# Stick-breaking attention inside a hybrid decoder layer: score products of two heads on the two row halves of TensorE

## The chip, the cores and the metric

One core of one Trainium2 chip runs the whole program. The metric is the device time of one execution in microseconds (us); lower is better. An execution is given with its profile's span, which is a little shorter than the device time.

## The reference, cut to what matters

One decoder layer on 512 tokens of width 1024: RMS norm, one wide projection, two mixers (stick-breaking attention with 8 heads of 64, and a gated linear recurrence), a merge, then a mixture of 16 experts, an embedding branch and a last norm. The change is in the attention:

```python
z = jnp.einsum('bhqd,bhkd->bhqk', q_blk, k).astype(jnp.float32) * scale
causal = key_pos[None, :] < q_pos[:, None]
log_not = jnp.where(causal, jax.nn.log_sigmoid(-z), 0.0)
suffix = lax.cumsum(log_not, axis=3, reverse=True) - log_not
w = jnp.where(causal, jnp.exp(jax.nn.log_sigmoid(z) + suffix), 0.0)
return jnp.einsum('bhqk,bhkd->bhqd', w.astype(v.dtype), v)
```

So the weight of key s for query t is sigmoid(z) at s times the product of sigmoid(-z) over the keys between s and t.

## The kernel before, in words

Everything is fp32 kept as two parts: hi, rounded to what TensorE reads in one pass, and lo, the rest. A product is three products (hi with hi, hi with lo, lo with hi), written by the helper mm3 (L1644 to L1646). Weights come in chunks of 1 MB, 128 x 2048: SyncE loads a chunk into a raw slot (L678), ScalarE writes its hi part (hi_part, L888), VectorE its lo part (lo_part, L1201), and TensorE reads both. There are three slots for the split parts, and four for raw chunks before the experts. A load waits for the lo_part of the chunk that last had its slot. Chunks 0 to 17 are columns of w_in, 18 and 19 w_rnn_o, 20 and 21 w_attn_o, 22 to 25 w_out.

The order of the front of the layer is a list, JOBS, that every engine walks. After the projections and the recurrence, each head h has these jobs:

- ("z", h): scores. TensorE makes 4 query tiles of 128 with 128, 256, 384 or 512 keys each, three products per tile, into banks 2 to 4 (L1748 to L1750). A head has 64 features, so the products use 64 of the 128 rows: rows 0 to 63 for even heads, 64 to 127 for odd ones. ScalarE writes beta = sigmoid(z) and rest = sigmoid(-z) (L1004, L1005), GpSimd masks the diagonal blocks of beta (L796), VectorE runs a backward multiplying scan of rest into left (L1329), the recurrence of the title, and multiplies beta by left shifted by one column (L1340). left has one column more per tile, set to one by four memsets (L1320).
- ("wT", h): ten transposes of beta into banks 5 to 7 (L1760), evicted as wT_hi by ScalarE (L1013) and wT_lo by VectorE (L1349).
- ("pv", h): weights times v, 12 products into bank 0 or 1 (mm3), evicted as o_hi (L1026) and o_lo (L1356).
- ("g", m): the fillers, 24 products each of a gate projection, which need none of this. ScalarE evicts them through a sigmoid and sends them to memory (L985, L987).

For one head the order is z, filler, pv of the head before, filler, wT. pv, fillers and projections take banks 0 and 1 in turn. After four heads q, k and v of the next four are projected. After the last head come the products of the recurrent branch (yr), pv of the last head, the attention output (ya), the gates' reload from memory (L1020) and the merge on VectorE.

Of the kernel before, what the change touches and what calls it, by code (L numbers as in the profile page):

```python
# [19 lines left out]
ALU = mybir.AluOpType  # L20
# [8 lines left out]
P = 128  # L29
# [25 lines left out]
def trunk(nc, x, p, norm_mix, w_in, conv_w, conv_b, w_rg_a, b_rg_a, w_rg_x, b_rg_x, rg_lambda,  # L55
# [61 lines left out]
    raw_slot = [c % RAW_SLOTS if c < C_MORE else slot_order[(c - C_MORE) % MORE_SLOTS] for c in range(C_END)]  # L117
# [74 lines left out]
    def add_z(h):  # L192

        for b in range(3):
            banks.take(("z", h, b), 2 + b)
        JOBS.append(("z", h))

    def add_wT(h):

        for b in range(3):  # L200
            banks.take(("wT", h, b), 5 + b)
        JOBS.append(("wT", h))

    fillers = [("g", m) for m in range(2 * KD)]
    for g in range(2):
        if g == 1:
            for b in range(2):
                add(("q", g, b))
            add(("pv", H // 2 - 1))
            for kind in ("k", "v"):  # L210
                for b in range(2):
                    add((kind, g, b))
        for h in range(4 * g, 4 * g + 4):
            add_z(h)
            add(fillers.pop(0))
            if h % 4 > 0:
                add(("pv", h - 1))
            add(fillers.pop(0))
            add_wT(h)
    for m in range(KD // 2):  # L220
        add(("yr", m))
    add(("pv", H - 1))
# [57 lines left out]
    with ExitStack() as ctx:  # L280
# [110 lines left out]
        left_at = {i: z_at[i] + n for n, i in enumerate(sorted(range(T), key=lambda i: z_at[i]))}  # L391
        wT_hi = at("wT_hi", [P, W5], RT + 15 * KB + 32, F32R)
        wT_lo = at("wT_lo", [P, W5], RT + 20 * KB + 32, F32R)
# [126 lines left out]
        ones_set = sem("left_ones_set")  # L520
# [139 lines left out]
        def _(sp):  # L660
# [4 lines left out]
            def load(c, it, src):  # L665

                s = raw_slot[c]
                if raw_nth[c] > 1 or not isinstance(it, int) or it > 0:

                    first = isinstance(it, int) and it == 0 and c < C_MORE + RAW_SLOTS  # L670
                    last = c - (RAW_SLOTS if first else MORE_SLOTS)
# [78 lines left out]
        def _(pool):  # L750
# [28 lines left out]
            for job in JOBS:  # L779
# [10 lines left out]
                elif job[0] == "z":  # L790

                    for b in range(3):
                        wait_read(pool, ("z", job[1], b))
                        for i, _ in Z_IN[b]:
                            d = beta[:, z_at[i] + P * i:z_at[i] + P * i + P]
                            pool.affine_select(out=d, in_=d, compare_op=ALU.is_gt, fill=0.0, base=0,  # L796
                                               pattern=[[-1, P]], channel_multiplier=1).then_inc(beta_masked, 1)
# [81 lines left out]
        def _(act):  # L879
# [38 lines left out]
            for job in JOBS:  # L918
# [46 lines left out]
                elif kind in ("q", "k", "v"):  # L965
# [5 lines left out]
                    if g == 1:  # L971
# [3 lines left out]
                        else:  # L975
                            wait_full(act, ("wT", H // 2 - 1, 2))
# [12 lines left out]
                elif kind == "yr":  # L989
                    m = job[1]  # L990
                    b = wait_full(act, job)
                    if m == 0:
                        wait_full(act, ("z", H - 1, 2))
                    act.activation(yr[:, m, :], b[:], copy).then_inc(free_of(job), 1)
                elif kind == "z":
                    h = job[1]
                    if h == 0:
                        act.wait_ge(rg_done, RB)
                    else:
                        wait_full(act, ("wT", h - 1, 2))  # L1000
                    for b in range(3):
                        zb = wait_full(act, ("z", h, b))
                        cols = slice(HALF * b, HALF * b + FILL[b])
                        act.activation(beta[:, cols], zb[:, 0:FILL[b]], ACT.Sigmoid)  # L1004
                        act.activation(rest[:, cols], zb[:, 0:FILL[b]], ACT.Sigmoid, scale=-1.0)\  # L1005
                            .then_inc(free_of(("z", h, b)), 1)
                elif kind == "wT":
                    h = job[1]
                    if h > 0:
                        wait_full(act, ("pv", h - 1))  # L1010
# [1047 lines left out]
```

## Time and profile before

| what | value |
| --- | --- |
| three timed runs | 762.39, 766.06, 767.1 us |
| their median | 766.06 us |
| the profiled execution | 761.03 us |
| its span | 759.3 us |
| mean granted TensorE clock | 0.966 |
| PE (TensorE) busy | 712.4 us, 94% |
| DVE (VectorE) busy | 530.7 us, 70% |
| ACT (ScalarE) busy | 418.2 us, 55% |
| POOL (GpSimd) busy | 96.5 us, 13% |

Rows of the trace name an engine, a line of the kernel, an operation, the tile written and those read. "128x512 f32" is partitions by elements. A time in brackets is the idle time before an instruction and what ended it. PEld is the load of TensorE's stationary operand, which overlaps its products. Ends of products are modelled; the pace is read from start to start. PEclk of 1.00 is 2.4 GHz, and the lower level is 1.2 GHz.

### The profile page before, as it was taken

The page shows a single profiled execution, that of the slowest core. Times are in us where ns is not written, and L with a number is a line of the kernel's source. Part 1 is how long each engine was busy: PE and PEld are TensorE (multiplying, and loading weights), DVE is VectorE, ACT ScalarE, POOL GpSimd, SP SyncE. Part 2 cuts the span into 40 slices and gives each one's busy share as a digit, 9 for nine tenths or more (in the row PEclk, how much of TensorE's full clock was granted, in tenths as well). Part 3 has the DMA queues.
Part 4 walks back from the last instruction along what each step waited for, and adds up shares of the span by engine and source line. Part 5 has one row for each costly group of instructions (what it writes and reads, how often), then busy time and mean ns, then how long its engine had stood idle before and what let it go on. Part 6 is the DMA issues. An engine that isn't in the chain of part 4 may idle for free.

```text
span 759.3 us, 9670 instructions
## 1 busy us (share of the span) xinstructions
PE 712.4 (94%) x3423; PEld 596.9 (79%) x3423; DVE 530.7 (70%) x593; ACT 418.2 (55%) x455; POOL 96.5 (13%) x129
## 2 busy tenths in 40 slices
PE   5999999999999999999479999999999999968994
PEld 5778878888888888888468888888888888857783
DVE  5859495652554436745569999999999999966625
ACT  7483835533243442132247778787777878752713
POOL 3040411100111141000140000000000000004101
PEclk9999999999999999999579999999999999988998
DMA  8831324223133284443448999999999999787002
GB/s 243 276 112 55 113 68 153 84 86 110 56 99 136 85 293 137 152 162 129 168 138 326 401 411 402 421 417 415 419 417 404 420 413 412 305 322 259 1 1 111
DMA packets 57186, 173.33 MB, mean 228 GB/s; under 512 B 8096, under 2 KB 27072, under 8 KB 44736
## 3 DMA queue, kind: packets, MB, share of 16 engines
q1 hardware_dynamic: 47872, 146.67, 50.8%
q10 hardware_dynamic: 5824, 13.63, 4.9%
q0 software_dynamic: 3456, 12.58, 4.6%
q8 instruction: 20, 0.33, 0.2%
q14 instruction: 14, 0.11, 0.1%
HBM read 156.10 MB, written 16.78 MB: 228 GB/s over the span
## 4 chain that ended last, share of the span: by engine, by line
PE 80%; DVE 9%; DMA 4%; ACT 3%; issue 3%; POOL 1%; SPq 0%; POOLq 0%; DVEq 0%; ACTq 0%
PE bank L1644 24%; PE bank L1646 24%; PE bank L1645 24%; PE bank L1880 2%; DVE wlo L1201 1%; DVE xc L1274 1%; PE bank L1760 1%; DMA raw<-in_w_in_dram 1%; PE bank L1914 1%; PE bank L1748 1%; DMA yg<-expert_out_scratch,slot_i 1%; DMA h_scratch<-h 1%; PE bank L1804 1%; ACT whi L888 1%; PE bank L1749 1%
## 5 line engine op out<-in xcount | busy, mean ns | idle before, releaser
L1201 DVE TENSOR_TENSOR wlo<-raw,whi 128x2048 fp32r<-128x2048 f32 x126 | 288.1, 2297 | 62.9 <-ACT whi L888 54.5
L888 ACT ACTIVATE whi<-raw 128x2048 fp32r<-128x2048 f32 x126 | 242.4, 1924 | 79.5 <-PE bank L1646 73.4
L1644 PE MATMUL bank<-whi,XT_hi 128*128 128x512 f32 x256 | 103.8, 405 | 1.7 <-DVE XT_lo L1500 1.5
L1644 PE MATMUL bank<-hT_hi,whi 128*128 128x512 f32 x256 | 101.9, 398 | 1.3 <-DVE hT_lo L1224 1.3
L1646 PE MATMUL bank<-whi,XT_lo 128*128 128x512 f32 x256 | 100.9, 394 | 0.0
L1645 PE MATMUL bank<-wlo,XT_hi 128*128 128x512 f32 x256 | 100.8, 394 | 0.0
L1646 PE MATMUL bank<-hT_hi,wlo 128*128 128x512 f32 x256 | 100.5, 393 | 0.0
L1645 PE MATMUL bank<-hT_lo,whi 128*128 128x512 f32 x256 | 100.4, 392 | 0.0
L1644 PEld LDWEIGHTS bank<-hT_hi,whi 128*128 128x128 f32 x256 | 48.5, 189 | 12.5 <-issue 1.9
L1644 PEld LDWEIGHTS bank<-whi,XT_hi 128*128 128x128 f32 x256 | 48.9, 191 | 11.6 <-DVE XT_lo L1500 1.9
L1646 PEld LDWEIGHTS bank<-whi,XT_lo 128*128 128x128 f32 x256 | 48.6, 190 | 10.7
L1646 PEld LDWEIGHTS bank<-hT_hi,wlo 128*128 128x128 f32 x256 | 48.5, 189 | 10.4
L1645 PEld LDWEIGHTS bank<-wlo,XT_hi 128*128 128x128 f32 x256 | 48.8, 190 | 9.2
L1645 PEld LDWEIGHTS bank<-hT_lo,whi 128*128 128x128 f32 x256 | 48.4, 189 | 9.6
L1644 PE MATMUL bank<-whi,heT_hi 128*128 128x512 f32 x128 | 51.2, 400 | 1.5 <-DVE heT_lo L1547 1.5
L1645 PE MATMUL bank<-wlo,heT_hi 128*128 128x512 f32 x128 | 51.0, 398 | 0.0
L1646 PE MATMUL bank<-whi,heT_lo 128*128 128x512 f32 x128 | 50.9, 398 | 0.0
L1349 DVE TENSOR_TENSOR wT_lo<-bank,wT_hi 128x512 fp32r<-128x512 f32 (+1 forms) x24 | 13.0, 595 | 44.6 <-ACT wT_hi L1013 44.6
L985 ACT ACTIVATE stage<-bank 128x512 f32<-128x512 f32 x16 | 9.6, 602 | 54.8 <-PE bank L1646 54.8
L796 POOL TENSOR_SCALAR_AFFINE_SELECT beta<-beta 128x128 f32<-128x128 f32 x32 | 16.3, 531 | 151.0 <-ACT rest L1005 151.0
L825 POOL COPY idx_now<-token_of 128x1 int32<-128x1 int32 x14 | 9.2, 659 | 198.7 <-PE bank L1880 192.1
L1644 PEld LDWEIGHTS bank<-whi,heT_hi 128*128 128x128 f32 x128 | 24.7, 193 | 7.0 <-DVE heT_lo L1547 1.7
(265 smaller groups left out, 1250.0 us busy)
## 6 DMA issues: line engine op xcount, KB each, us to landing
raw<-in_w_exp_gate_dram SPq DMA_DIRECT2D x32, 1024.0 KB, 10.5
raw<-in_w_exp_up_dram SPq DMA_DIRECT2D x32, 1024.0 KB, 9.0
raw<-in_w_exp_down_dram SPq DMA_DIRECT2D x32, 1024.0 KB, 9.9
raw<-in_w_in_dram SPq DMA_DIRECT2D x17, 1024.0 KB, 5.3
expert_out_scratch<-Y SPq DMA_DIRECT2D x16, 512.0 KB, 5.8
gates_scratch<-stage ACTq DMA_DIRECT2D x16, 256.0 KB, 2.0
raw<-in_w_out_dram SPq DMA_DIRECT2D x4, 1024.0 KB, 5.1
raw<-in_w_ple_gate_dram SPq DMA_DIRECT2D x4, 1024.0 KB, 11.5
```

The costliest lines, as they stand in the source:

```text
L796: pool.affine_select(out=d, in_=d, compare_op=ALU.is_gt, fill=0.0, base=0, pattern=[[-1, P]], channel_multiplier=1).then_inc(beta_masked, 1)
L825: pool.tensor_copy(idx_now[par][:], token_of[:, 4 * e + 8:4 * e + 9]).then_inc(index_ready, 1)
L888: act.activation(whi[c % SPLIT_SLOTS][:], raw[raw_slot[c]][:], copy).then_inc(hi_ready, 1)
L985: act.activation(stage[s][:], b[:], ACT.Sigmoid).then_inc(free_of(job), 1)
L1201: dve.tensor_tensor(wlo[c % SPLIT_SLOTS][:], raw[raw_slot[c]][:], whi[c % SPLIT_SLOTS][:].bitcast(F32), ALU.subtract).then_inc(lo_ready, 1)
L1274: step(dve.scalar_tensor_tensor(out=xc[s][:], in0=xrp[s][:, j:j + S], scalar=taps[j], in1=xc[s][:], op0=ALU.mult, op1=ALU.add))
L1349: dve.tensor_tensor(wT_lo[:, cols], wb[:, 0:FILL[b]], wT_hi[:, cols].bitcast(F32), ALU.subtract).then_inc(free_of(("wT", h, b)), 1)
L1644: pe.matmul(dst, lhs[0], rhs[0], start=first, stop=False)
L1645: pe.matmul(dst, lhs[0], rhs[1], start=False, stop=False)
L1646: return pe.matmul(dst, lhs[1], rhs[0], start=False, stop=last)
L1748: pe.matmul(zt, q[0], k[0], start=True, stop=False, skip_group_check=True)
L1880: ins = pe.transpose(b[:, P * k:P * k + P], X[par][:, 4 * a + k::KD], ident[:])
```

## The change

Jobs z and wT are made for a pair of heads. Banks 2 to 4 hold the first head, banks 5 to 7 the second, for scores and for transposes alike. In z each of the twelve products is issued for the first head and right behind it for the second, so that products alternate between rows 0 to 63 and 64 to 127. beta, rest, wT_hi and wT_lo get a second set; room for it is made by writing the scan over rest (left is gone, with its memsets) and by giving raw slots 2 and 3 away: chunks 4 to 21 use slots 0 and 1 alone, and the first w_out chunk waits for the last pv job. The order of a pair is z, filler, pv, filler, pv, filler, wT, filler in the second pair of each group of four heads; in the first pair it has no pv. The last pair has two fillers ahead of wT and none behind.

On TensorE, the first rows of a z job before (x2 is two instructions in a row):

```order
L1748 MATMUL bank<-k_hi,q_hi 128x512
L1749 MATMUL bank<-k_lo,q_hi 128x512
L1750 MATMUL bank<-k_hi,q_lo 128x512
L1748 MATMUL bank<-k_hi,q_hi 128x384
L1749 MATMUL bank<-k_lo,q_hi 128x384
```

and in the changed kernel:

```order
L1755 MATMUL bank<-k_hi,q_hi 128x512 x2
L1755 MATMUL bank<-k_lo,q_hi 128x512 x2
L1755 MATMUL bank<-k_hi,q_lo 128x512 x2
L1755 MATMUL bank<-k_hi,q_hi 128x384 x2
L1755 MATMUL bank<-k_lo,q_hi 128x384 x2
```

The number of products is the same; each now stands beside that of the other head.

On VectorE, from the scores of one head to the eviction of its pv job, before (wlo is a lo_part):

```order
L1329 SCALAR_TENSOR_TENSOR left<-rest,unseen 128x512
L1329 SCALAR_TENSOR_TENSOR left<-rest,unseen 128x384
L1329 SCALAR_TENSOR_TENSOR left<-rest,unseen 128x128
L1329 SCALAR_TENSOR_TENSOR left<-rest,unseen 128x256
L1340 TENSOR_TENSOR beta<-beta,left 128x512
L1340 TENSOR_TENSOR beta<-beta,left 128x384
L1340 TENSOR_TENSOR beta<-beta,left 128x128
L1340 TENSOR_TENSOR beta<-beta,left 128x256
L1201 TENSOR_TENSOR wlo_60<-raw_52,whi_57 128x2048
L1356 TENSOR_TENSOR o_lo<-bank,o_hi 64x512
```

and in the changed kernel, from the second head of a pair on (the first head's eight rows, with rest_131 and beta_129, stand ahead of these):

```order
L1339 SCALAR_TENSOR_TENSOR rest_132<-rest_132,unseen 128x384
L1339 SCALAR_TENSOR_TENSOR rest_132<-rest_132,unseen 128x128
L1339 SCALAR_TENSOR_TENSOR rest_132<-rest_132,unseen 128x256
L1348 TENSOR_TENSOR beta_130<-beta_130,rest_132 128x511
L1348 TENSOR_TENSOR beta_130<-beta_130,rest_132 128x383
L1348 TENSOR_TENSOR beta_130<-beta_130,rest_132 128x127
L1348 TENSOR_TENSOR beta_130<-beta_130,rest_132 128x255
L1217 TENSOR_TENSOR wlo_60<-raw_50,whi_57 128x2048
L1365 TENSOR_TENSOR o_lo<-bank,o_hi 64x512 x2
L1217 TENSOR_TENSOR wlo_58<-raw_49,whi_55 128x2048
```

The lo_part and the two evictions of pv now wait in the queue behind sixteen rows of a pair, not behind eight.

```diff
-    raw_slot = [c % RAW_SLOTS if c < C_MORE else slot_order[(c - C_MORE) % MORE_SLOTS] for c in range(C_END)]
+    C_RNN, C_ATT = chunk_of["ro", 0], chunk_of["ao", 0]
+    raw_slot = [c % 2 if RAW_SLOTS <= c < C_RNN else (c - C_RNN) % 2 if C_RNN <= c < C_ATT
+                else (c - C_RNN - 2) % RAW_SLOTS if C_ATT <= c < C_MORE
+                else c % RAW_SLOTS if c < C_MORE else slot_order[(c - C_MORE) % MORE_SLOTS] for c in range(C_END)]
+    prev_in_slot = [max([b for b in range(c) if raw_slot[b] == raw_slot[c]], default=None) for c in range(C_END)]
...
+        for s in range(2):
+            for b in range(3):
+                banks.take(("z", pr, s, b), 2 + 3 * s + b)
...
-        for h in range(4 * g, 4 * g + 4):
-            add_z(h)
+        for pr in range(2 * g, 2 * g + 2):
+            add_z(pr)
+            for s in range(2):
+                add(fillers.pop(0))
+                if pr % 2 > 0:
+                    add(("pv", 2 * pr - 2 + s))
             add(fillers.pop(0))
-            if h % 4 > 0:
-                add(("pv", h - 1))
-            add(fillers.pop(0))
-            add_wT(h)
+            if pr == PAIRS - 1:
+                add(fillers.pop(0))
+            add_wT(pr)
+            if pr < PAIRS - 1:
+                add(fillers.pop(0))
...
-        beta = at("beta", [P, W5], RT)
-        rest = at("rest", [P, W5], RT + 5 * KB)
-        left = at("left", [P, W5 + T], RT + 10 * KB)
+        beta = [at("beta0", [P, W5], RT), at("beta1", [P, W5], RAW0 + 16 * KB)]
+        rest = [at(f"rest{s}", [P, W5], RT + 5 * KB + 5 * KB * s) for s in range(2)]
+        wT_hi = [at(f"wT_hi{s}", [P, W5], RT + 15 * KB + 5 * KB * s, F32R) for s in range(2)]
+        wT_lo = [at(f"wT_lo{s}", [P, W5], RAW0 + 21 * KB + 5 * KB * s, F32R) for s in range(2)]
...
+                if c == C_ATT + 2:
+                    wait_full(sp, ("pv", H - 1))
...
-                            dve.tensor_tensor_scan(left[:, left_at[i]:left_at[i] + w][:, ::-1],
-                                                   rest[:, z_at[i]:z_at[i] + w][:, ::-1],
-                                                   unseen[:, HALF - w:][:, ::-1], 1.0,
-                                                   ALU.mult, ALU.max).then_inc(left_ready, 1)
+                                left = rest[s][:, z_at[i]:z_at[i] + w][:, ::-1]
+                                dve.tensor_tensor_scan(left, left, unseen[:, HALF - w:][:, ::-1], 1.0,
+                                                       ALU.mult, ALU.max).then_inc(left_ready, 1)
...
-                            pe.matmul(zt, q[0], k[0], start=True, stop=False, skip_group_check=True)
-                            pe.matmul(zt, q[0], k[1], start=False, stop=False, skip_group_check=True)
-                            ins = pe.matmul(zt, q[1], k[0], start=False, stop=True, skip_group_check=True)
-                        ins.then_inc(full_of(("z", h, b)), 1)
+                            zt = [t[:, col:col + seen[i]] for t in zb]
+                            for n, (qt, kt) in enumerate(((q_hi, k_hi), (q_hi, k_lo), (q_lo, k_hi))):
+                                ins = [pe.matmul(zt[s], qt[heads[s], lp, P * i:P * i + P], kt[heads[s], lp, 0:seen[i]],
+                                                 start=(n == 0), stop=(n == 2), skip_group_check=True)
+                                       for s in range(2)]
+                        for s in range(2):
+                            ins[s].then_inc(full_of(("z", pr, s, b)), 1)
```

## Rows read from the trace of the kernel before

**Rows 1.** The page, part 4: shares of the chain that ended last.

```profile
PE 80%; DVE 9%; DMA 4%; ACT 3%; issue 3%; POOL 1%; SPq 0%; POOLq 0%; DVEq 0%; ACTq 0%
```

**Rows 2.** Stretches of the attention: engines' busy time, granted clock, DMA share.

```profile
core 0: us, PE busy (x) PEld busy (x) DVE busy (x) ACT busy (x) POOL busy (x), PEclk, DMA share, GB/s
100.60:200.66 100.06, 98.38 (x520) 84.32 (x521) 53.18 (x72) 40.24 (x62) 8.14 (x16) 1.00 0.28 95
200.66:289.02 88.36, 88.36 (x424) 73.93 (x425) 41.91 (x54) 37.87 (x61) 18.30 (x23) 0.98 0.42 143
```

**Rows 3.** The eight score stretches, 2.07 to 2.13 us each: sum and mean.

```profile
sum 16.86, PE 16.86 PEld 14.61 DVE 10.14 ACT 14.46 POOL 0.00; mean PE 2.11 PEld 1.83 DVE 1.27 ACT 1.81 POOL 0.00
```

**Rows 4.** TensorE in order of time: score job of head 1.

```profile
114.89 0.49 PE L1748 MATMUL bank<-k_hi,q_hi 64*128 64x512 f32 x1
115.22 0.39 PE L1749 MATMUL bank<-k_lo,q_hi 64*128 64x512 f32 x1
115.46 0.39 PE L1750 MATMUL bank<-k_hi,q_lo 64*128 64x512 f32 x1
...
116.40 0.27 PE L1750 MATMUL bank<-k_hi,q_lo 64*128 64x128 f32 x1
116.51 0.33 PE L1748 MATMUL bank<-k_hi,q_hi 64*128 64x256 f32 x1
116.68 0.28 PE L1749 MATMUL bank<-k_lo,q_hi 64*128 64x256 f32 x1
116.80 0.28 PE L1750 MATMUL bank<-k_hi,q_lo 64*128 64x256 f32 x1
117.01 0.50 PE L1644 MATMUL bank<-hT_hi,whi 128*128 128x512 f32 x1
```

**Rows 5.** Weight loads of the same job, in order of time.

```profile
116.23 0.18 PEld L1749 LDWEIGHTS bank<-k_lo,q_hi 64*128 64x128 f32 x1
116.34 0.19 PEld L1750 LDWEIGHTS bank<-k_hi,q_lo 64*128 64x128 f32 x1
```

**Rows 6.** VectorE in order of time, around the scores of head 2.

```profile
131.92 1.62 DVE L1349 TENSOR_TENSOR wT_lo<-bank,wT_hi 128x512 fp32r<-128x512 f32 x3 [5.90 <-ACT wT_hi L1013]
133.67 3.22 DVE L1329 TENSOR_TENSOR_SCAN left<-rest,unseen 128x512 f32<-128x512 f32 x4
136.82 1.66 DVE L1340 TENSOR_TENSOR beta<-beta,left 128x512 f32<-128x512 f32 x4
138.41 2.28 DVE L1201 TENSOR_TENSOR wlo<-raw,whi 128x2048 fp32r<-128x2048 f32 x1
141.60 0.70 DVE L1356 TENSOR_TENSOR o_lo<-bank,o_hi 64x512 fp32r<-64x512 f32 x1 [0.91 <-ACT o_hi L1026]
```

**Rows 7.** ScalarE and VectorE behind the score job that starts at 200.66.

```profile
201.69 0.60 ACT L1004 ACTIVATE beta<-bank 128x512 f32<-128x512 f32 x1 [2.07 <-PE bank L1750]
...
204.14 1.95 ACT L888 ACTIVATE whi<-raw 128x2048 fp32r<-128x2048 f32 x1
...
202.87 3.22 DVE L1329 TENSOR_TENSOR_SCAN left<-rest,unseen 128x512 f32<-128x512 f32 x4 [2.46 <-ACT rest L1005]
```

**Rows 8.** TensorE's waits (total us, times, longest), and the stretch behind the second.

```profile
PE bank L1748 <- DVE v_lo L1310: 3.4, 2, 1.7
...
202.74:206.50 3.76, 3.76 (x11) 2.98 (x11) 3.63 (x5) 3.35 (x6) 2.03 (x4) 0.55 0.00 0
```

**Rows 9.** TensorE: first products of a pv job and of the filler behind.

```profile
122.58 0.40 PE L1644 MATMUL bank<-wT_hi,v_hi 128*128 128x512 f32 x1
124.45 0.44 PE L1644 MATMUL bank<-hT_hi,whi 128*128 128x512 f32 x1
```

**Rows 10.** Chunk 6's lo part, chunk 8's hi part; DMA issues, us to landing.

```profile
74.64 2.29 DVE L1201 TENSOR_TENSOR wlo<-raw,whi 128x2048 fp32r<-128x2048 f32 x1
...
89.08 1.90 ACT L888 ACTIVATE whi<-raw 128x2048 fp32r<-128x2048 f32 x1
...
raw<-in_w_in_dram SPq DMA_DIRECT2D x17, 1024.0 KB, 5.3
...
gate_a<-gates_scratch ACTq DMA_DIRECT2D x1, 2048.0 KB, 17.3
```

More of the change, by code:

```diff
@@ L190, in trunk, with add_z, add_wT @@
     add_rec(3)
[L192 to L202, printed above, removed]
+    PAIRS = H // 2
+    def add_z(pr):
+        for s in range(2):
+            for b in range(3):
+                banks.take(("z", pr, s, b), 2 + 3 * s + b)
+        JOBS.append(("z", pr))
+    def add_wT(pr):
+        for s in range(2):
+            for b in range(3):
+                banks.take(("wT", pr, s, b), 2 + 3 * s + b)
+        JOBS.append(("wT", pr))
     fillers = [("g", m) for m in range(2 * KD)]
@@ L208, in trunk @@
                 add(("q", g, b))
-            add(("pv", H // 2 - 1))
+            for h in range(H // 2 - 2, H // 2):
+                add(("pv", h))
             for kind in ("k", "v"):
@@ L668, in load @@
                 if raw_nth[c] > 1 or not isinstance(it, int) or it > 0:
-                    first = isinstance(it, int) and it == 0 and c < C_MORE + RAW_SLOTS
-                    last = c - (RAW_SLOTS if first else MORE_SLOTS)
+                    last = prev_in_slot[c] if isinstance(it, int) and it == 0 else c - MORE_SLOTS
                     sp.wait_ge(lo_ready, last + 1 + PER_IT * it)
@@ L790, in _ @@
                 elif job[0] == "z":
[L792 to L797, printed above, removed]
+                    for s in range(2):
+                        for b in range(3):
+                            wait_read(pool, ("z", job[1], s, b))
+                            for i, _ in Z_IN[b]:
+                                d = beta[s][:, z_at[i] + P * i:z_at[i] + P * i + P]
+                                pool.affine_select(out=d, in_=d, compare_op=ALU.is_gt, fill=0.0, base=0,
+                                                   pattern=[[-1, P]], channel_multiplier=1).then_inc(beta_masked, 1)
             pool.wait_ge(gates_in[1], 16)
@@ L1001, in _ @@
[L1001 to L1006, printed above, removed]
[L1007 to L1015 removed]
+                        wait_full(act, ("wT", pr - 1, 1, 2))
@@ new lines, in _ @@
+                    for s in range(2):
+                        for b in range(3):
+                            zb = wait_full(act, ("z", pr, s, b))
+                            cols = slice(HALF * b, HALF * b + FILL[b])
+                            act.activation(beta[s][:, cols], zb[:, 0:FILL[b]], ACT.Sigmoid)
+                            act.activation(rest[s][:, cols], zb[:, 0:FILL[b]], ACT.Sigmoid, scale=-1.0)\
+                                .then_inc(free_of(("z", pr, s, b)), 1)
+                elif kind == "wT":
+                    pr = job[1]
+                    if pr > 0:
+                        wait_full(act, ("pv", 2 * pr - 1))
+                    for s in range(2):
+                        for b in range(3):
+                            wb = wait_full(act, ("wT", pr, s, b))
+                            act.activation(wT_hi[s][:, HALF * b:HALF * b + FILL[b]], wb[:, 0:FILL[b]], copy)\
+                                .then_inc(wT_hi_ready, 1)
+                    if pr == PAIRS - 1:
@@ L1342, in _ @@
[L1342 to L1350 removed]
+                    pr = job[1]
@@ L1731, in _ @@
                 elif kind == "z":
[L1734 to L1737 removed]
+                    pr = job[1]
+                    g, lp = pr // 2, pr % 2
+                    if lp == 0:
                         for key in ("q", "k", "v"):
```

110 lines of the change are left out of this document (45 added, 65 removed).

## The prediction

> **What bounds the kernel now.** I read the chain that ended last first, then the stretches, and last the order of time on each engine. TensorE holds 80% of the chain [rows 1], so the question is where it waits, and what it does in the stretch that the change touches. Attention with its filler products runs from 100.60 to 289.02 us. TensorE is busy 98.38 of the first 100.06 us there and 88.36 of the other 88.36 [rows 2]. The missing 1.7 us is its wait for v_lo ahead of a group's first score job (z); that wait occurs twice, 3.4 us in all [rows 8], and the change leaves it. So this stretch is TensorE's own work in a row. A microsecond taken out of its instructions moves all that follows, and delay on VectorE or ScalarE costs nothing until TensorE has to wait.
>
> The score jobs hold 16.86 us of that in eight stretches, 2.11 each [rows 3]. After 289 us nothing changes but the start: those stages are released by what the attention leaves, so a gain is carried to the end.
>
> **The change part by part.**
>
> *Score products.* Twelve products per head become twelve couples, one on rows 0 to 63, one on rows 64 to 127, with a bank each. In one head's job [rows 4] the pace is 0.23 us for 512 columns (115.22 to 115.46), 0.12 for 256 (116.68 to 116.80) and 0.11 for 128 (116.40 to 116.51). Half as many columns should take half the time, and 128 don't: something other than columns sets 0.11. The weight loads [rows 5] follow each other at the same 0.11 (116.23 to 116.34), so I take 0.11 as the pace of a load. A job also loses 0.10 on entry (the first product takes 0.33, not 0.23), 0.09 on leaving (116.80 to 117.01 for one of 256 columns) and 0.05 ahead of the third bank (116.51 to 116.68).
>
> The trace shows no two halves at work together, so the couple is bounded from both sides:
> - Columns side by side and loads side by side: a pair of heads takes what one takes, 2.11 us. Saved: 4 x 2.11 = 8.4 us.
> - Columns side by side, loads one after the other at 0.11: a couple of 512 columns takes 0.23 (two loads, 0.22, just fit), each narrower one 0.22. Sum: 3 x 0.23 + 9 x 0.22 = 2.67, and 0.24 around it: 2.9. Before it was 2 x 2.11 = 4.22; saved 1.3 x 4 = 5.3 us.
> - No overlap: only the passages between kinds of job go, 0.24 x 4 = 1.0 us saved.
> - Below nothing: if every change of half cost the 0.10 of a passage, 23 changes would make a pair 2.3 - 0.24 = 2.1 us longer, 8.2 us in all.
>
> I take the second. The rows nearest to a couple show loads that never came closer than 0.11, also when their product was short; that columns can run beside each other has only the separate halves and banks for it. The Trainium skill, TensorE: Matmul & The Clock Gate, Part 3 (Packing small matmuls), says that products on different row groups run together and that loads overlap products of another group; its four 32-row tiles at 512 columns gave 3.07 times, not 4. By its span model a pair would cost about one head's job, which is the first case; no run here shows it yet.
>
> *Transposes and pv.* The same 80 transposes and 96 products. Twenty transposes now stand together, and one filler follows them, so that the banks 2 to 7, now shared by scores and transposes, are free for the next pair: VectorE's evictions, the later ones, take 1.6 us a head [rows 6] and begin about 2 us after the first transpose, so end at 5.3; the next score job comes at 2.4 + 5.5 = 7.9. Cost nothing; without the filler 2.9 us a pair.
>
> *VectorE.* Per head 3.15 us of scans and 1.6 of products [rows 6], unchanged (the product is one column narrower, the scan writes over its input). Four memsets and their wait go (0.1 us, beside TensorE's work). What changes is that both heads stand in one block ahead of everything else in its queue. From the start of a score job VectorE begins 2.2 us later [rows 7] (TensorE's start is 200.66), 2.4 when a gate tile is evicted first. Block 2 x 4.74 gives 11.9, lo_part 2.2 gives 14.1, then the o_lo of the pair's first pv job 0.7: 14.8. TensorE asks for that bank at its second pv job: 2.9 + 5.6 + 1.9 + 5.5 = 15.9 us after the same start (a filler is 117.01 to 122.58, a pv job 122.58 to 124.45) [rows 4, 9]. It holds with 1.1 us to spare, in pairs 1 and 3. In the other pairs the first reader is the transpose: weights of the second head ready at 11.9, asked for at 2.9 + 3 x 5.5 = 19.4. In the very first pair everything starts at VectorE's 106.8 and ends at 116.3, asked for at 120.1. So no wait. The Trainium skill, TensorEngine Tiling (Array Packing), Performance Considerations, warns that faster packed products leave the emptying of PSUM as the bound. By that rule the gain would shrink to what these 1.1 us allow; the rows say that it doesn't come into play, with little room.
>
> *ScalarE.* Twelve sigmoids in one block, 4.9 us instead of 2.45 [rows 7], then a split of 1.9 and the gate tile, evicted at about 8.6 us; its bank is asked for at 10.4 us (pairs 1 and 3) or 14.0. In the first pair, where ScalarE starts at 105.6, it is 113.1 against 114.6. No wait.
>
> *Loads.* With two slots a load of w_in waits for the lo_part two chunks back instead of four. The tightest case is chunk 8: its slot is free at 76.93, the transfer takes 5.3, so it is there at 82.2; ScalarE takes it at 89.08 [rows 10]. In the attention a chunk lasts 11 us and more, so there is more room. The first two w_out chunks wait for the last pv job: issued at about 273 instead of 242 and 259. Behind them in SP's queue stand only the later w_out chunks. They meet the gate reload (17.3 us for gate_a), and the first lands by 284 at worst; ScalarE wants it when the last yr product is done, 289.02 - 5.3 = 283.7. If it were 3 us late, the product chain on VectorE behind it would be too, but TensorE has 22 us of ya products and then 11 us of half-sums before it needs the last merged tile. Cost nothing.
>
> *Sum.* The profiled execution took 761.03 us. 761.0 - 5.3 = 755.7. It lies below all three timed runs (762.39 to 767.1, median 766.06), and the mean of the four is 764.1. From the mean the forecast is 758.8, from the median 760.8. I give 760.
>
> **The rivals.**
> - *B, loads side by side too:* a pair at 2.1 us, 8.4 saved: 757. For it: the halves have their own rows for the weights. Against: 0.11 between any two loads so far. 27%.
> - *C, no overlap:* 1 us saved, 764. For it: TensorE starts products in order, and the halves might share what brings the columns. Against: both read rows that the other doesn't. 14%.
> - *D, VectorE becomes the wait:* the scan in place, read and written backwards over one tile, is slower. Spare are 1.1 us in pairs 1 and 3, so it decides from 0.6 us more per head on. At twice the time (3.15 us more per head) the second pv job waits 6.3 - 1.1 = 5.2 us in two pairs, and in the first pair the transposes wait 116.3 + 6.3 - 121.3 = 1.3: 11.7 us lost against 5.3 gained, 6.4 slower: 772. Against: products in place take no longer than others, 1.6 us for four. 6%.
> - *E, the 0.10 at every change of half:* 8 slower, 774. Nothing speaks for it but that the price of a passage exists. 3%.
> - *Beside all of them, the clock:* after the second wait for v_lo the granted clock was 0.55 for 3.8 us, so mostly 1.2 GHz; before it the engine had idled 1.7 us and done one score job. Products there took 0.43 us instead of 0.23, 1.6 us lost. The same wait ahead of 100.60 cost no clock (1.00 over the first stretch) [rows 2, 8]. It can go either way: plus or minus 1.6.
>
> **How the numbers follow.** The forecast itself has 50%, B 27, C 14, D 6, E 3. The range reaches from B with the clock regained (764.1 - 8.4 - 1.6 = 754) to C and a little of D, 768; 753.5 to 768. About 1% (7.7 us) is what a measurement of this kernel can tell from no change. Faster by more: B in most cases, and a tenth of the forecast's: 27%. Slower by more: E and some of D, 6%. The rest, 67%, within 1%.
>
> **What would show it.** The score stretches: 2.9 us per pair for the forecast, 2.1 for B, 4.0 for C; in the order of time, starts of a couple close together and then a gap of 0.22 at every width. VectorE's scans still 3.15 us for four and no idle time of TensorE that ends with o_lo (D otherwise). No idle time of ScalarE ahead of a split that ends with a transfer. I would be wrong if the stretch from the first score job to the first ya product (188.4 us before) became shorter by less than 3 or more than 7 us, or if the time saved there came back before the end.

## The result, and the profile after

| | before | changed |
| --- | --- | --- |
| median of the timed runs | 765.7 us (5 runs, 762.35 to 767.1) | 751.26 us (5 runs, 749.41 to 752.72) |
| ratio to before, 95% interval | 1 | 0.9836 (0.9809 to 0.9864) |
| the profiled execution | 761.03 us | 752.46 us |
| its span, mean granted clock | 759.3 us, 0.966 | 750.5 us, 0.966 |

The changed kernel is 1.6% faster. The forecast was 760.0 us with a range down to 753.5: the direction was right, the size was not.

The stretches of the changed kernel, in the columns of [rows 2]: first the score jobs of the four pairs, which answer to [rows 3], then what stands behind the first of them, then the whole stretch from the first score job to the first ya product, and what is behind it.

```profile
101.12:104.37 3.25, 3.25 (x24) 2.96 (x25) 3.11 (x5) 1.28 (x1) 0.00 (x0) 0.61 0.02 5
128.96:131.08 2.12, 2.12 (x25) 1.85 (x24) 0.00 (x0) 1.55 (x3) 0.00 (x0) 1.00 0.26 98
198.10:200.23 2.13, 2.13 (x24) 1.98 (x24) 0.00 (x0) 1.10 (x3) 0.00 (x0) 1.00 0.04 8
224.46:226.59 2.13, 2.13 (x26) 1.86 (x25) 0.00 (x0) 1.56 (x3) 0.00 (x0) 1.00 0.26 99
...
104.37:106.80 2.43, 2.43 (x11) 2.06 (x10) 1.54 (x3) 0.78 (x2) 0.00 (x0) 0.82 0.00 0
...
101.12:280.16 179.04, 177.25 (x944) 151.54 (x945) 94.60 (x122) 78.25 (x123) 30.73 (x39) 0.99 0.39 132
280.16:750.50 470.34, 435.61 (x2039) 362.83 (x2037) 366.75 (x361) 279.27 (x253) 45.69 (x60) 0.95 0.73 288
```

And the same two stretches of the kernel before:

```profile
100.60:289.02 188.42, 186.74 (x944) 158.25 (x945) 95.09 (x126) 78.11 (x123) 26.44 (x39) 0.99 0.35 118
289.02:759.30 470.28, 435.82 (x2039) 362.80 (x2037) 366.80 (x361) 279.27 (x253) 45.74 (x60) 0.95 0.73 287
```

Three things are to be seen. A pair of heads takes 2.12 to 2.13 us, and one head alone took 2.11: two heads now cost what one did. (The first pair took 3.25 at a granted clock of 0.61, so mostly at 1.2 GHz. More on that below.) The stretch from the first score job to the first ya product became 9.4 us shorter, on the same 944 products. And what stands behind it took 470.3 us in both kernels: all of the gain is carried to the end, and none is made there. The profiled spans differ by 8.8 us, since the stretch also begins 0.5 us later.

TensorE in order of time in the second pair's job: its first products and two of its narrowest. They answer to the rows of one head's job in [rows 4]:

```profile
128.96 0.50 PE L1755 MATMUL bank<-k_hi,q_hi 64*128 64x512 f32 x2
129.30 0.40 PE L1755 MATMUL bank<-k_lo,q_hi 64*128 64x512 f32 x2
129.53 0.39 PE L1755 MATMUL bank<-k_hi,q_lo 64*128 64x512 f32 x2
...
130.35 0.28 PE L1755 MATMUL bank<-k_lo,q_hi 64*128 64x128 f32 x2
130.46 0.28 PE L1755 MATMUL bank<-k_hi,q_lo 64*128 64x128 f32 x2
```

and its weight loads, which answer to [rows 5]:

```profile
130.29 0.20 PEld L1755 LDWEIGHTS bank<-k_lo,q_hi 64*128 64x128 f32 x2
130.40 0.20 PEld L1755 LDWEIGHTS bank<-k_hi,q_lo 64*128 64x128 f32 x2
```

Each row holds two instructions, one per head, that started together. Couples follow at 0.23 us for 512 columns and 0.11 for 128, which is the pace that single products had before. The loads come in twos as well, each two 0.11 behind the last. So 0.11 is the pace of loads within one half of the rows, and the other half keeps the same pace beside it. The Trainium skill, TensorE: Matmul & The Clock Gate, Part 3 (Packing small matmuls), has loads overlap products of another row group and a pack last about as long as one product; this trace agrees, 2.12 against 2.11.

What else the prediction leaned on: VectorE in order of time, through both heads of the same pair (one head's scans and products, then the other's; compare [rows 6]).

```profile
131.25 3.11 DVE L1339 TENSOR_TENSOR_SCAN rest<-rest,unseen 128x512 f32<-128x512 f32 x4 [5.00 <-ACT rest L1020]
134.28 1.99 DVE L1348 TENSOR_TENSOR beta<-beta,rest 128x511 f32<-128x511 f32 x4
136.20 3.05 DVE L1339 TENSOR_TENSOR_SCAN rest<-rest,unseen 128x512 f32<-128x512 f32 x4
139.17 1.66 DVE L1348 TENSOR_TENSOR beta<-beta,rest 128x511 f32<-128x511 f32 x4
140.75 2.28 DVE L1217 TENSOR_TENSOR wlo<-raw,whi 128x2048 fp32r<-128x2048 f32 x1
142.95 0.68 DVE L1365 TENSOR_TENSOR o_lo<-bank,o_hi 64x512 fp32r<-64x512 f32 x1
```

The scans in place took 3.11 and 3.05 us for four, against 3.22 before. The first o_lo of the pair ends at 143.63, 14.7 us behind the start of the score job (14.8 was forecast). TensorE's second pv job starts here:

```profile
144.02 0.39 PE L1653 MATMUL bank<-wT_hi,v_hi 128*128 128x512 f32 x1
```

It had no wait, but 0.4 us to spare and not 1.1, since TensorE arrives 15.1 us behind that start and not 15.9: the score job is 0.8 shorter than forecast. And of TensorE's waits the one on which the change has no hold is still there, as in [rows 8]:

```profile
PE bank L1755 <- DVE v_lo L1326: 3.7, 2, 1.9
```

The loads gave no wait either. SyncE issues the first w_out chunks at 269.46, and ScalarE's split of the first begins at 280.86 without idle time that a transfer ended:

```profile
269.46 0.92 SPq L691 DMA_DIRECT2D raw<-in_w_out_dram  x2
...
280.86 1.91 ACT L902 ACTIVATE whi<-raw 128x2048 fp32r<-128x2048 f32 x1
```

### The profile page after: what moved, and what is told of

Same layout as the page of the kernel before. It is cut to its first block, busy times and chain, and to the rows that moved or that the text cites. A ratio compares the mean times of both kernels' runs of the same rounds, so it can differ in the third digit from the quotient of the medians.

```text
span 750.5 us, 9663 instructions
## 1 busy us (share of the span) xinstructions
PE 703.4 (94%) x3423; PEld 590.8 (79%) x3423; DVE 530.4 (71%) x589; ACT 418.4 (56%) x455; POOL 100.8 (13%) x129
## 4 chain that ended last, share of the span: by engine, by line
PE 80%; DVE 9%; DMA 4%; ACT 3%; issue 3%; POOL 1%; SPq 0%; POOLq 0%; DVEq 0%; ACTq 0%
PE bank L1653 25%; PE bank L1655 24%; PE bank L1654 24%; PE bank L1889 2%; DVE wlo L1217 1%; PE bank L1755 1%; DVE xc L1290 1%; PE bank L1769 1%; DMA raw<-in_w_in_dram 1%; PE bank L1923 1%; DMA yg<-expert_out_scratch,slot_i 1%; PE bank L1813 1%; DMA h_scratch<-h 1%; ACT whi L902 1%; ACT hT_hi L921 1%
## 5 line engine op out<-in xcount | busy, mean ns | idle before, releaser
L1653 PEld LDWEIGHTS bank<-whi,XT_hi 128*128 128x128 f32 x256 | 48.9, 191 | 11.6 <-DVE XT_lo L1509 1.9
L810 POOL TENSOR_SCALAR_AFFINE_SELECT beta<-beta 128x128 f32<-128x128 f32 x32 | 20.6, 681 | 124.0 <-ACT rest L1020 124.0
L1339 DVE TENSOR_TENSOR_SCAN rest<-rest,unseen 128x512 f32<-128x512 f32 (+3 forms) x32 | 24.7, 829 | 13.6 <-ACT rest L1020 13.6
```

The costliest lines, as they stand in the source:

```text
L1339: dve.tensor_tensor_scan(left, left, unseen[:, HALF - w:][:, ::-1], 1.0, ALU.mult, ALU.max).then_inc(left_ready, 1)
L1653: pe.matmul(dst, lhs[0], rhs[0], start=first, stop=False)
```

## How the runs are read: work, and time at 1.2 GHz

Every run lists its span and its mean granted clock. With two levels, 1.2 and 2.4 GHz, the time at the lower one is span x 2 x (1 - clock). TensorE's work takes twice as long there, so half of that time is what the clock costs, at most (waits cost the same at either level), and span less that half is what is left for work and waits. Runs of one kernel scatter (standard deviation) by some 2 us in span, but by less in this remainder, 0.9 for before and 0.8 for the changed kernel (up to 1.6 for others), so small effects are read from it. Means over the timed runs listed with their clock, those of the result (changed) and of the experiments:

| kernel | runs | span | at 1.2 GHz | remainder |
| --- | --- | --- | --- | --- |
| before | 57 | 761.9 | 54.3 | 734.7 |
| changed | 10 | 749.7 | 48.1 | 725.7 |
| e1, no alternation | 12 | 759.5 | 56.3 | 731.3 |
| e2, two slots alone | 12 | 761.7 | 52.4 | 735.5 |
| e3 and e7, filler before scores | 12 | 748.5 | 52.9 | 722.1 |
| e4, before with filler first | 12 | 761.1 | 54.3 | 733.9 |
| e5, both on one half | 12 | 763.6 | 61.7 | 732.7 |
| e6, triples | 4 | 749.1 | 46.4 | 725.9 |
| e8, changed, v waited late | 5 | 747.1 | 46.9 | 723.6 |
| e9, before, v waited late | 6 | 755.7 | 47.9 | 731.8 |
| e10, no alternation, v waited late | 4 | 751.2 | 46.6 | 727.9 |

The standard error of the time at 1.2 GHz is 0.5 us for before, 1.3 for changed and 0.9 to 2.5 us for the others. From before to changed the mean span fell by 12.2 us: 9.0 in the remainder, and 3.1 as half of 6.2 us less at 1.2 GHz (6.2 with a standard error of 1.4).

## The experiments

**a0: the changed kernel again,** beside the first experiments, with nothing edited.

> The changed kernel once more, as the common measure for this call. The two profiles differ by 8.8 us of span (759.3 and 750.5), the medians by 14.4 (765.7 and 751.3). If the profile shows the whole gain and the kernel before was merely caught in a good execution, the clocks and spans of the runs before scatter from 759 to 765 and the changed one's from 747 to 751, and this call again gives 12 to 15 us between medians. If the 14 us came from the chip of that call, this one gives about 9.

Measured: 751.52 us, ratio 0.9851 (0.9828 to 0.9875), 11.6 us under the median of before. That lies between the two cases expected; the gain repeats.

**e1: pairs, but no alternation.** The twelve products of the first head, then the twelve of the second; order of jobs, slots and VectorE's block stay as changed.

```diff
-                    for b in range(3):
-                        zb = [wait_free(pe, ("z", pr, s, b)) for s in range(2)]
...
+                    for s in range(2):
+                        for b in range(3):
+                            zb = wait_free(pe, ("z", pr, s, b))
...
+                                    ins = pe.matmul(zb[:, col:col + seen[i]], qt[heads[s], lp, P * i:P * i + P],
+                                                    kt[heads[s], lp, 0:seen[i]],
```

> The changed kernel with all twelve products of the first head issued before the twelve of the second; pairs, banks, order of jobs, slots and the scan in place stay. If the gain is the two halves working side by side, a pair's score job goes from 2.13 us back to some 4.0 and the kernel is 7 to 8 us slower than the changed one, still 1 to 5 faster than the kernel before. If the gain comes from the grouping by pairs (fewer passages, twenty transposes together), it stays within 2 us of the changed one.

Measured: 761.43 us, ratio 0.9979 (0.9964 to 0.9995). Stretches of e1: the first pair's job, what follows it, and the second pair's.

```profile
102.64:107.47 4.83, 4.83 (x24) 4.32 (x24) 4.62 (x7) 1.28 (x1) 0.00 (x0) 0.71 0.01 3
107.47:111.50 4.03, 4.03 (x11) 3.16 (x11) 2.88 (x5) 3.86 (x9) 2.70 (x4) 0.50 0.00 0
...
133.57:137.19 3.62, 3.62 (x25) 3.25 (x25) 1.33 (x2) 3.05 (x8) 1.30 (x2) 1.00 0.19 72
```

In the second pair's job, the ninth product of the first head and what starts beside it (the row of x2 is the first head's tenth and the second head's first):

```profile
135.09 0.27 PE L1755 MATMUL bank<-k_hi,q_lo 64*128 64x128 f32 x1
135.09 0.50 PE L1755 MATMUL bank<-k_hi,q_hi 64*128 64x512 f32 x2
```

What follows: the alternation itself is worth 761.43 - 751.52 = 9.9 us, 5.6 of it in the remainder. The work accounts for (3.62 - 2.12) x 4 = 6.0. At the border of the two heads some products still run side by side, which makes it 3.62 and not the 4.03 of e5 below. The rest of the difference is time at 1.2 GHz, 56.3 against 48.1.

**e2: the two slots alone.** The kernel before, with its raw slots 2 and 3 given away as in the change.

```diff
+    raw_slot = [c % 2 if RAW_SLOTS <= c < C_RNN else (c - C_RNN) % 2 if C_RNN <= c < C_ATT
...
+                if c == C_ATT + 2:
+                    wait_full(sp, ("pv", H - 1))
```

> The kernel before with only the raw slots as in the changed one: chunks 4 to 21 in slots 0 and 1, the first w_out chunk after the last pv job. If the loads have the room that I counted, within 2 us of the kernel before. If fewer slots cost (a split that waits for a transfer) it is slower by 3 us or more, and the score products gained more than the total shows; if later loads take traffic from the others and help, it is faster by 3 or more.

Measured: 763.63 us, ratio 1.0 (0.9983 to 1.0017). The fewer slots cost nothing that these runs can tell, as the prediction had it (the remainder is 0.8 us higher, with standard errors of 0.4 and 0.1).

**e5: both heads on one half.** As changed, but both products of a couple read rows 0 to 63. The second head's scores are computed here from the first head's q and k; time alone is read.

```diff
-                    heads = [slice(HD * s, HD * s + HD) for s in range(2)]
+                    heads = [slice(0, HD) for s in range(2)]
```

> The changed kernel with the couples kept, but both products of each on rows 0 to 63: the second head's scores are computed from the first head's q and k. If it is the two halves that work side by side, a pair's score job is 3.6 to 4.0 us as with no alternation, and the time is that run's, 761. If two products to different banks overlap whatever rows they use, it stays at 2.13 and 751.

Measured: 765.48 us, ratio 1.002 (1.0 to 1.0041). Stretches of e5: the job of the first pair, that of the second, and the stretch behind the third pair's.

```profile
101.72:107.94 6.22, 6.22 (x25) 5.68 (x25) 4.86 (x8) 2.61 (x4) 0.17 (x1) 0.60 0.01 3
134.63:138.66 4.03, 4.03 (x26) 3.60 (x25) 1.23 (x1) 2.44 (x5) 1.28 (x1) 1.00 0.17 65
...
210.32:215.00 4.68, 4.68 (x12) 3.71 (x12) 4.68 (x8) 4.68 (x9) 3.54 (x7) 0.50 0.00 0
```

What follows: the same 24 instructions, in the same order with the same banks, take 4.03 us on one half and 2.12 on two. So the gain is the second half working beside the first, and neither the order of heads nor the banks. (A half is here the rows of the array together with the partitions that its operands are read from; no run tells the two apart.) The time missed the 761 us that were expected: e5 has the most time at 1.2 GHz of all, 61.7 us against 56.3 in e1, and 1.4 us more in the remainder, which four jobs of 4.03 instead of 3.62 account for.

**e6: triples.** The three products of a query tile for one head, then the three for the other: the half changes at every third product and not at every one.

```diff
-                            for n, (qt, kt) in enumerate(((q_hi, k_hi), (q_hi, k_lo), (q_lo, k_hi))):
...
+                            for s in range(2):
+                                for n, (qt, kt) in enumerate(((q_hi, k_hi), (q_hi, k_lo), (q_lo, k_hi))):
```

> The changed kernel with the halves changed after three products instead of after each (a tile's three for the first head, then its three for the second). If TensorE starts a product as soon as its half is free and the one ahead of it has started, only the first of each three can overlap the last of the other half: three of a half are in a row, so a pair's job takes about two thirds of the way back, 3 us (2.13 + 0.6 x 1.5). If it looks further ahead, it stays at 2.1; if any change of half needs the other to end, 3.6.

Measured: 750.95 us, ratio 0.9823 (0.9791 to 0.9855); the same as the changed kernel. Its second pair, as a stretch and in TensorE's order of time:

```profile
129.46:131.58 2.12, 2.12 (x25) 1.87 (x24) 0.00 (x0) 1.55 (x3) 0.00 (x0) 1.00 0.26 98
```

```profile
129.46 0.50 PE L1757 MATMUL bank<-k_hi,q_hi 64*128 64x512 f32 x2
129.80 0.40 PE L1757 MATMUL bank<-k_lo,q_hi 64*128 64x512 f32 x2
130.03 0.40 PE L1757 MATMUL bank<-k_hi,q_lo 64*128 64x512 f32 x2
```

What follows: in the program the second head's first product stands behind three of the first head's, and yet the two start together at 129.46. A product of one half starts although two of the other half stand between it and the one that runs: each half goes through its own sequence. The Trainium skill, in the same Part 3, calls the starts of products monotone in program order; this trace differs, and the measurement decides.

**e11: sixes.** Two query tiles (six products) of one head, then six of the other, and so again.

```diff
+                    for part in ((0, 1), (2,)):
                         for s in range(2):
+                            todo = [(b, i, col) for b in range(3) for i, col in Z_IN[b]]
+                            todo = todo[:2] if part == (0, 1) else todo[2:]
+                            for b, i, col in todo:
```

> The changed kernel with the half changed after six products (two tiles of the first head, the same two of the second, then the other two). With changes after three the score job of a pair was still 2.13 us, with one change after twelve 3.62. If a half can run ahead by six products, 2.1; if by three, the last three of each block overlap the first three of the next: about 2.7 to 2.9.

Measured: 755.39 us in one run. Its second pair, as a stretch and in TensorE's order of time:

```profile
128.51:131.20 2.69, 2.69 (x25) 2.46 (x24) 0.41 (x1) 2.13 (x5) 0.38 (x1) 1.00 0.26 97
```

```profile
128.51 0.49 PE L1757 MATMUL bank<-k_hi,q_hi 64*128 64x512 f32 x1
128.84 0.39 PE L1757 MATMUL bank<-k_lo,q_hi 64*128 64x512 f32 x1
129.08 0.39 PE L1757 MATMUL bank<-k_hi,q_lo 64*128 64x512 f32 x1
129.08 0.49 PE L1757 MATMUL bank<-k_hi,q_hi 64*128 64x512 f32 x1
```

What follows: now the second head's first product (the last row) starts beside the third of the first head, 0.57 us behind the first one, and the job takes 2.69 us, 0.57 more than in couples or threes. When it starts, three products of the other half stand between it and the one that runs; while there were four or five, it didn't start. So here the reach was three. e1 agrees: there the second head's first product starts at 135.09 beside the ninth of the first head, with three waiting between them, and the 0.41 us by which e1's job is shorter than e5's is about what those three take. Why it is three stays open.

**e3 and e7: a filler before the scores.** In the changed kernel TensorE waits 1.8 us for v_lo ahead of each group's first score job. These put a filler there that needs no v_lo; e7 is the same kernel on another chip.

```diff
+            if pr % 2 == 0:
+                add(fillers.pop(0))
             add_z(pr)
...
-            add(fillers.pop(0))
+            if pr % 2 > 0:
+                add(fillers.pop(0))
```

> The changed kernel with the first filler of each group of four heads moved ahead of the first score job, where TensorE waits 1.8 us for v_lo. If the wait is only that, it goes: 3.6 us less than the changed kernel, and with it the stretches at 1.2 GHz behind it (1.5 us in the profile), 5 in all. If VectorE's block of two heads then comes too late for the transposes (11.9 us against 2.1 + 11 = 13.2 after the score job's start, less in the first pair), some of it comes back as a wait ahead of the transposes.

> The changed kernel with a filler ahead of each group's first score job, once more: its six runs scattered from 747.8 to 753.3 with two clocks, 0.961 and 0.967 to 0.970, and the profile at 0.961 had 4.5 us more at 1.2 GHz in the stretch of the logits products. If that place falls by the luck of the moment, the median over both calls is about 750, and the runs at 0.966 and more are 3 us faster than the changed kernel's. The TensorE work and waits alone should again be 3.6 us less than the changed kernel's (span without half of the time at 1.2 GHz: 722 against 725.6).

Measured: 750.99 us, 0.9831 (0.9804 to 0.9858), and 750.71 us, 0.9818 (0.979 to 0.9846). The remainder fell by 3.6 us, which is the two waits. The time at 1.2 GHz rose from 48.1 to 52.9, which takes 2.4 of that back (the rise has a standard error of 2.0); the 5 us that were expected did not come. Where it fell in the profiled executions: a stretch of e3 in the logits, and the one of a0 with the same end, whose start lies 0.65 us earlier in the work.

```profile
341.00:356.50 15.50, 14.72 (x69) 13.03 (x69) 4.54 (x6) 0.72 (x2) 1.10 (x2) 0.58 0.20 80
```

```profile
345.60:356.85 11.25, 10.47 (x75) 9.21 (x74) 5.18 (x8) 0.72 (x2) 1.10 (x2) 0.89 0.33 134
```

Nothing in the order of work differs there between the two kernels. From 340 to 400 us the granted clock of the profiled executions was 0.77 in before, changed and a0, 0.69 in e3, 0.74 in e7, e8 and e9, and 0.83 in e1, e5, e6 and e10. Why the clock fell earlier or later there stays open.

**e4: the kernel before with the filler first.** The same edit for the unchanged kernel.

```diff
+            if h % 4 == 0:
+                add(fillers.pop(0))
             add_z(h)
-            add(fillers.pop(0))
             if h % 4 > 0:
+                add(fillers.pop(0))
                 add(("pv", h - 1))
```

> The kernel before with one filler of each group of four heads moved ahead of the group's first score job; heads still one by one. The changed kernel's runs spend some 6 us less of the span at 1.2 GHz than the kernel before (clock 0.968 against 0.9645), and no profile of mine shows where. If it is the single-half score job right behind the wait for v_lo that lets the clock fall, this kernel loses the wait (3.4 us of TensorE idle, less up to 1 where the first head's weights now come late) and up to 3 us of clock: 5 to 6 faster than before, clock at 0.967 or more. If the clock has nothing to do with that place, 3 us faster and the clock stays at 0.9645.

Measured: 762.34 us, ratio 0.9977 (0.9953 to 1.0001), and no less time at 1.2 GHz. Its profiled execution was the slowest of the twelve (766.73 us; the fastest took 759.6), but its stretches say why it tells little: with one filler fewer between scores and transposes, the wait moved to the first transposes, which need VectorE's beta, and the clock was low behind it.

```profile
112.88:114.85 1.97, 0.00 (x0) 0.00 (x1) 1.91 (x5) 0.60 (x1) 0.00 (x0) 1.00 0.38 138
114.85:120.27 5.42, 5.42 (x22) 4.57 (x23) 2.51 (x4) 3.19 (x7) 0.29 (x1) 0.57 0.04 16
120.27:128.44 8.17, 8.17 (x25) 6.52 (x25) 6.23 (x9) 2.79 (x4) 2.00 (x3) 0.66 0.05 11
```

It doesn't take the wait away, so it is no test of what the wait costs. The next three are.

**e8, e9, e10: the wait for v moved to where v is read.** Scores need q and k alone; v is first read by a group's first pv job. The wait goes there, in the changed kernel (e8), in the kernel before (e9), and in e1's (e10).

```diff
-                        for key in ("q", "k", "v"):
+                        for key in ("q", "k"):
...
+                    if h % 4 == 0:
+                        for j in range(2):
+                            wait_read(pe, ("v", h // 4, j))
```

> The changed kernel with TensorE's wait for v moved from the first score job of a group of four heads to that group's first pv job, the first that reads v; order of work as in the changed kernel. The two waits of 1.8 us go, so TensorE's work and waits (span without half of the time at 1.2 GHz) fall from 725.6 to 722. If the clock falls because the engine idles and then works on scores, it has no reason to fall there now, and the time is 3.6 us or more under the changed kernel: 747 or less. If the clock merely falls later instead, as in the logits products with a filler first, 750.

> The kernel before with the same edit: heads one by one, no wait for v ahead of scores. If the 6.7 us of additional time at 1.2 GHz that the kernel before has over the changed one (54.5 against 47.8 us a run) are lost behind that wait, its clock rises to 0.967 or more and it is 3.4 us (the waits) and up to 3.3 us (half of 6.7) faster: 756 to 758. If they are lost elsewhere the clock stays at 0.9642 and it is 3.4 us faster: 760.

> The same edit in the kernel without alternation, whose group starts have 3.6 us of products on one half at a time behind the wait (56.3 us a run at 1.2 GHz). If wait and half-used array together make the clock fall, 3.5 us of wait and some 4 of clock go: 754, clock 0.967 or more. If the half-used array alone does it, the clock stays near 0.963: 758.

Measured: e8 748.33 us (747.12 to 751.92), ratio 0.9807 (0.9781 to 0.9833); e9 757.81 us, 0.992 (0.9896 to 0.9944); e10 753.3 us, 0.9876 (0.9848 to 0.9903). e9's stretches behind both groups' first score jobs, where [rows 8] had 0.55 behind the second:

```profile
99.27:101.37 2.10, 2.10 (x13) 1.82 (x12) 2.07 (x4) 1.66 (x2) 0.00 (x0) 1.00 0.03 8
101.37:112.40 11.03, 11.03 (x49) 9.07 (x49) 9.69 (x20) 5.13 (x9) 2.03 (x4) 1.00 0.05 18
199.71:210.74 11.03, 11.03 (x49) 9.07 (x49) 7.02 (x9) 3.98 (x7) 2.03 (x4) 1.00 0.31 92
```

And e8's first pair, with what stands behind it:

```profile
99.55:101.65 2.10, 2.10 (x25) 1.83 (x24) 2.06 (x4) 1.67 (x2) 0.00 (x0) 1.00 0.03 8
101.65:119.50 17.85, 16.74 (x75) 13.52 (x74) 16.49 (x25) 10.16 (x17) 5.14 (x8) 1.00 0.08 29
...
113.95 0.47 PE L1653 MATMUL bank<-hT_hi,whi 128*128 128x512 f32 x1 [1.11 <-ACT stage L999]
```

What follows: without the wait the granted clock stays at 1.00 behind these jobs in the profiled executions, and the three kernels come to the same time at 1.2 GHz within their errors of 1.5 to 2.5 us: 46.9, 47.9 and 46.6 us. e8 saves 2.1 us of the remainder and not 3.6, because a new wait of 1.11 us shows in the first pair: ScalarE evicts the gate tile behind its block of twelve sigmoids, and TensorE, which no longer waits ahead of the scores, comes for that bank too early. e8 has the lowest median measured here, 15 us under before and about 3 under the change; its interval is not clear of that of the change, nor of those of e3 and e7, but its remainder is lower than that of the change, 723.6 against 725.7 with standard errors of 0.6 and 0.3.

The table that these runs make, us at 1.2 GHz in an execution:

| score jobs | wait for v_lo present | wait gone |
| --- | --- | --- |
| both halves, 2.1 us a pair | 48.1 (e6: 46.4) | 46.9 (e3 and e7: 52.9) |
| one half, 2.1 us a head (before) | 54.3 (e2: 52.4) | 47.9 |
| one half, then the other, 3.6 us a pair (e1) | 56.3 | 46.6 |
| one half, 4.0 us a pair (e5) | 61.7 | not tried |

With the wait there, the time at 1.2 GHz rises with the time that TensorE spends on one half alone behind it. Moving the wait took 6.4 us off before and 9.7 off e1 (standard errors 1.6 and 1.8), and 1.2 off the changed kernel, within its error of 2.8. So idle time and then products on one half, two in a row, are what these means speak for as the cost in clock. They don't show it. They are totals, and where the time fell can be seen in one execution of each kernel alone. There before spent 3.4 us at 1.2 GHz behind its second wait (3.76 at 0.55, [rows 8]), e1 6.8 behind its first (the first two of its stretches above), and e9, e8 and e10 none behind these jobs; so far it fits. But the changed kernel, whose products use both halves, also spent 3.4 there (3.25 at 0.61 and 2.43 at 0.82): no less than before. And e3 and e7, without the wait and on both halves, have 52.9. That the change runs 6.2 us less at 1.2 GHz is measured, and half of it, 3.1 us, is part of the gain; that it is less because both halves are at work behind the wait is argued from the means.

## Why the prediction was wrong, by its own steps

- **The step that failed: "loads one after the other at 0.11".** The trace of before showed loads never closer than 0.11, and I read that as the pace of one shared loader. But in it no load for one half alone stood next to one for the other: loads that close had rows in common (the same half, or all 128), so the rows could not tell a shared pace from one that each half has for itself. Couples took 0.11 at 128 columns and a pair 2.12 us, not 2.9. That is rival B, priced at 8.4 us saved and given 27%; the forecast had 5.3. Missed: 3.1 us. e5 shows that it is the halves; e6 shows that strict alternation isn't needed.
- **The clock was called plus or minus 1.6, "either way".** The term was too small. It had been seen that 1.6 us were lost behind the second wait, in one execution. Over 57 runs of before and 10 of the changed kernel the loss became 3.1 us smaller, with a standard error of 0.7. e9 gets as much by moving the wait: 6.2 us in all, of which 2.9 are in the remainder and 3.2 the clock. Why the loss is smaller in the changed kernel is not shown. The two profiled executions have none of this gain: each spent 3.4 us at 1.2 GHz behind one of the waits, and they differ by 8.8 us in span at a clock of 0.966 both.
- **Transposes "cost nothing": nearly.** They gained a little. Twenty together take 2.10 us; ten alone took 1.14 on average (9.12 over the eight jobs). 9.12 - 4 x 2.10 = 0.7 us.
- **The sum.** 5.3 forecast, 3.1 more by the loads and 0.7 by the transposes make 9.1, against 9.0 in the remainder and 9.4 less 0.5 in the profile. With 3.1 for the clock it is 12.2, the difference of the mean spans. With the base below, 1.7 + 3.1 + 0.7 + 3.1 = 8.6 of the 8.7 us between the 760 forecast and the 751.26 measured; that it closes so well is partly luck, as the clock term alone has an error of 0.7.
- **The base.** The mean of four runs, 764.1, gives 758.8, and 760 was given; with the 5.3 saved that stands for a base of 765.3, and so do B's 757 and C's 764. The 57 runs of before have a mean of 763.6, so the forecast was 1.7 us too high by its base. The loads alone would not have put the time outside the range (763.6 - 8.4 = 755.2, above its end at 753.5); the clock did, on top of them.
- **What held.** No wait for o_lo (14.7 us against 14.8 forecast), but with 0.4 us spare and not 1.1, since a faster score job brings TensorE there earlier. The Trainium skill, TensorEngine Tiling (Array Packing), Performance Considerations, warns of just this emptying of PSUM; the rows show no wait yet. The scan in place is no slower (3.11 against 3.22), so D fell. Changes of half cost nothing, so E fell, and C with it. ScalarE's block takes 4.9 us as forecast (130.13 to 135.02). The slots and the later w_out loads cost nothing (e2, and the rows above). The stretch behind 280 us kept its length, so the whole gain was carried.
- **The test that was named** ("less than 3 or more than 7 us") gave 9.4: it called the forecast wrong, rightly.

What stays open: why the changed kernel runs less at 1.2 GHz, why the clock fell in the logits in the kernels with the filler first, and whether the 14.4 us between the medians of the first result, against 11.6 in the runs beside a0, is anything but the scatter of five runs each.

## What to carry to other kernels

Products with at most 64 rows for two independent heads, with a bank each, cost what one head's cost, as long as the halves change every third product or sooner; what is to be checked is whether the evictions, now twice as dense, still meet TensorE's later jobs. Read a pace as a shared limit only from rows in which the two things to be compared really used different parts. Before a wait is left in place as unchanged, look at the granted clock behind it: here two waits of 1.7 us in the kernel before cost about as much again in clock (2.9 and 3.2 us), and moving them to where their data is read took 5.5 us off it (763.3 to 757.81).

## What was not expected of the hardware

- Each half of TensorE's rows runs its own sequence of loads and products: two at 0.11 us each side by side, 24 products in 2.12 us, 4.03 on one half (1.9 times).
- In these orders a product started past at most three waiting products of the other half: 2.12 us a pair for couples and for threes, 2.69 for sixes, 3.62 for twelves.
- Waits of 1.7 us can cost clock by what follows them. Means of the time at 1.2 GHz were 48.1 us where the scores behind the waits ran on both halves, 54.3, 56.3 and 61.7 where they ran on one for 2.1, 3.6 and 4.0 us, and 46.6 to 47.9 with v waited for late; but 52.9 with a filler first, and the cause is not shown.
